# Output-weight product column half by column half, turns inside slots, four low parts on GpSimd

### What does this kernel compute?

```python
ua = oa @ w_out_a[layer]
ub = ob @ w_out_b[layer]
merged = jax.nn.sigmoid(ga) * ua + jax.nn.sigmoid(gb) * ub
h = h + merged @ w_out[layer]
hm = rmsnorm(h, norm_mlp_g[layer])
h = h + jnp.square(jax.nn.relu(hm @ w_up[layer])) @ w_down[layer]
```

### What was edited?

The w_out product is now laid out and done one column half after the other (both row halves of a column half, then the next), where before both column halves were done for one row half first. The slots in the order of use are 8 (`wo` 0,0), 9 (`wo` 0,1), 10 (`wo` 1,0), 11 (`wo` 1,1). The turn of `m` 0 moves between the two halves of slot 7, the turn of `hm` 0 from inside slot 11 to ahead of it, and the first half of slot 10 is done ahead of slot 9. The low parts of slots 7, 9, 11 and 13 are made by GpSimd, and VectorE's other splits move to other steps.

```diff
@@ -1375,8 +1375,8 @@
         return [("turn", x, g, 0)]
 
     steps = halves("ub", 0) + [("half", "ub", 1, 0)] + turn_of("oa", 0) + turn_of("oa", 1) + [("half", "ub", 1, 1)] + halves("ua", 0)
-    steps += [("half", "ua", 1, 0)] + turn_of("m", 0) + [("half", "ua", 1, 1), ("half", "wo", 0, 0)] + turn_of("m", 1)
-    steps += [("half", "wo", 1, 0), ("half", "wo", 0, 1), ("front", "wo", 1, 1)] + turn_of("hm", 0) + [("half", "wo", 1, 1)]
+    steps += [("half", "ua", 1, 0), ("front", "ua", 1, 1)] + turn_of("m", 0) + [("half", "ua", 1, 1), ("half", "wo", 0, 0)] + turn_of("m", 1)
+    steps += [("front", "wo", 1, 0), ("half", "wo", 0, 1), ("half", "wo", 1, 0)] + turn_of("hm", 0) + [("half", "wo", 1, 1)]
     steps += [("front", "up", 0, 0)] + turn_of("hm", 1) + [("half", "up", 0, 0), ("half", "up", 1, 0), ("half", "up", 0, 1), ("half", "up", 1, 1)]
     steps += [("half", "up", 2, 0)] + turn_of("r", 0) + [("half", "up", 2, 1)]
     steps += [("half", "dn", 0, 0)] + turn_of("r", 1) + [("half", "dn", 0, 1)]
@@ -1407,7 +1407,7 @@
     wide = {x: [s.sb(f"f_{x}t{i}", [P, n * P], F32R) for i in range(2)] for x, n in (("oa", KT), ("r", KT))}
     wide["ob"] = wide["m"] = rows.ob
     wide["hm"] = wide["oa"]
-    w_hi_done, w_lo_done, w_used = rows.hi_done, rows.lo_done, s.sem("f_w_used")
+    w_hi_done, w_lo_done, w_used, pool_lo_done = rows.hi_done, rows.lo_done, s.sem("f_w_used"), s.sem("f_pool_lo_done")
     last_loaded = s.sems("f_last_loaded", 2)
     gain_loaded, last_gain_loaded = s.sem("f_gain_loaded"), s.sem("f_last_gain_loaded")
     o_meaned, o_inverted, o_normed = s.sem("f_o_meaned"), s.sem("f_o_inverted"), s.sem("f_o_normed")
@@ -1436,9 +1436,10 @@
         count += not last
         slot_used.append((done, product_no[x, g] + 1) if last else (w_used, count))
 
-    wo = slot_of["wo", 0, 0] + RING2
-    LOW_SPLITS = {("ub", 0, 1): (), ("oa", 1, 0): (5, 6), ("ua", 0, 0): (), ("ua", 0, 1): (8,), ("m", 0, 0): (9,), ("ua", 1, 1): (10,),
-                  ("m", 1, 0): (11, 12), ("wo", 1, 0): (), ("wo", 0, 1): (wo + 1,), ("wo", 1, 1): (wo + 2,), ("up", 0, 0): (wo + 3, wo + 4)}
+    HIGH_SPLITS = {("ua", 1, 0): (), ("m", 0, 0): (10,)}
+    LOW_SPLITS = {("ub", 0, 1): (), ("oa", 1, 0): (5, 6), ("ub", 1, 1): (), ("ua", 0, 0): (), ("ua", 0, 1): (8,), ("ua", 1, 0): (), ("m", 0, 0): (),
+                  ("ua", 1, 1): (10,), ("m", 1, 0): (), ("wo", 0, 1): (12,), ("hm", 0, 0): (), ("wo", 1, 1): (14,), ("hm", 1, 0): (), ("up", 0, 0): (15, 16)}
+    POOL_SPLITS = (7, 9, 11, 13)
 
     def high_part(n):
         return high[n % RING2]
@@ -1448,7 +1449,9 @@
 
     def split_done(n):
 
-        return w_lo_done, n + 1
+        if n in POOL_SPLITS:
+            return pool_lo_done, POOL_SPLITS.index(n) + 1
+        return w_lo_done, n + 1 - len([x for x in POOL_SPLITS if x < n])
 
     def tiles_of(n, part):
 
@@ -1534,7 +1537,8 @@
                 pe.wait_ge(lo_done, turn_no[rows, tiles] + 1)
             if slot == slot_of["dn", 0, 0]:
                 pe.wait_ge(squared, 1)
-            pe.wait_ge(w_lo_done, slot + 1 + (slot == N - 1 and tiles4[0] > 0))
+            low_done, count = split_done(slot)
+            pe.wait_ge(low_done, count + (slot == N - 1 and tiles4[0] > 0))
             x_hi, x_lo = turned_rows(rows, tiles, 0), turned_rows(rows, tiles, 1)
             bank = blocks(bank)
             for k in tiles4:
@@ -1631,7 +1635,7 @@
                     row_norm()
             elif x == "up" and i == 1:
                 rectify(g)
-            for n in splits_behind(at):
+            for n in HIGH_SPLITS[steps[at][1:]] if steps[at][1:] in HIGH_SPLITS else splits_behind(at):
                 split(n)
         last_norm(0)
         last_norm(1)
@@ -1741,6 +1745,9 @@
         pool.tensor_scalar(o_mean[:, :], o_ssum[:, :], 1.0 / P, EPS, ALU.mult, ALU.add).then_inc(o_meaned, 1)
         pool.wait_ge(o_meaned, 1)
         pool.tensor_tensor(o_rstd[:, :], o_mean[:, :], minus_half[:, :], ALU.pow).then_inc(o_inverted, 1)
+        for n in POOL_SPLITS:
+            pool.wait_ge(w_hi_done, n + 1)
+            pool.tensor_tensor(as_in(rows.place(n), low_part(n)), runs_of(rows.place(n)), as_in(rows.place(n), high_part(n)), ALU.subtract).then_inc(pool_lo_done, 1)
         pool.wait_ge(meaned, 3)
         pool.tensor_tensor(rstd[:, 1:2], ssum[:, 2:3], minus_half[:, 0:1], ALU.pow).then_inc(rooted, 1)
 
@@ -1812,7 +1819,7 @@
         return [wide(w, k0, c * BANK) for k0 in (0, 4)]
 
     slots = [x for w in (w_out_b, w_out_a) for c in range(2) for x in product(w, c)]
-    slots += [wide(w_out, k0, c * BANK) for k0 in (0, 4) for c in range(2)]
+    slots += [x for c in range(2) for x in product(w_out, c)]
     slots += [wide(w_up, k0, c * BANK) for k0 in (0, 4) for c in range(2)] + product(w_up, 2)
     for f in range(D_FF // BANK):
         slots += product(w_up, f + 2) if 0 < f < D_FF // BANK - 2 else []
```

### Where does the old version spend its time?

The page is one execution under the profiler, slowest core; times in us unless marked ns, Lnnn a source line. Parts: engine busy times, 40 slices in busy tenths (PEclk is TensorE's granted clock), DMA queues, the critical chain, the costliest instruction groups (busy, mean ns, idle before and its releaser), DMA issues.

```text
span 695.4 us, 11427 instructions; the slowest of 8 cores (687.0 to 695.4 us)
## 1 busy us (share of the span) xinstructions
PE 663.1 (95%) x4504; PEld 628.0 (90%) x4504; DVE 504.0 (72%) x714; ACT 394.2 (57%) x608; POOL 102.1 (15%) x104
## 2 busy tenths in 40 slices
PE   3999979999999999999999999999997999999995
PEld 2999969999999999999999999999996877788884
DVE  4867896666765775676667567765857899999884
ACT  5645554454455555445545545454555886877772
POOL 1220140015004101500420141033011010000000
PEclk9999999999999999999999999999999999999998
DMA  8832212002401410230041022003259899999990
GB/s 243 266 133 72 91 52 102 32 1 89 155 1 39 144 32 1 82 128 4 31 153 33 1 82 102 32 32 121 92 173 332 282 275 320 308 324 319 312 345 34
DMA packets 41269, 93.38 MB, mean 134 GB/s; under 512 B 4720, under 2 KB 18032, under 8 KB 39680
## 3 DMA queue, kind: packets, MB, share of 16 engines
q1 hardware_dynamic: 41216, 92.65, 41.0%
HBM read 87.85 MB, written 0.52 MB: 127 GB/s over the span
## 4 chain that ended last, share of the span: by engine, by line
PE 70%; issue 19%; DVE 5%; DMA 4%; ACT 1%; SPq 0%; POOL 0%; POOLq 0%; ACTq 0%
PE banks L566 8%; PE banks L565 8%; PE banks L567 8%; PE banks L545 8%; PE banks L544 8%; PE banks L546 8%; PE banks L623 3%; DMA w_raw<-in_w_units 3%; PE banks L646 2%; PE banks L604 2%; PE banks L605 2%; DVE w_lo L1000 1%; PE banks L490 1%; DMA x_rows<-in_norm_mix_g 1%; DVE k_stack L1018 1%
## 5 line engine op out<-in xcount | busy, mean ns | idle before, releaser
L565 PE MATMUL banks<-w_lo,hn_hi 128*128 128x256 f32 (+1 forms) x520 | 147.6, 284 | 0.5 <-DVE w_lo L1000 0.5
L566 PE MATMUL banks<-w_hi,hn_lo 128*128 128x256 f32 (+1 forms) x520 | 147.1, 283 | 0.0
L567 PE MATMUL banks<-w_hi,hn_hi 128*128 128x256 f32 (+1 forms) x520 | 147.0, 283 | 0.0
L544 PE MATMUL banks<-hn_hi,w_lo 128*128 128x344 f32 (+1 forms) x384 | 125.3, 326 | 0.0
L545 PE MATMUL banks<-hn_lo,w_hi 128*128 128x344 f32 (+1 forms) x384 | 123.7, 322 | 0.0
L546 PE MATMUL banks<-hn_hi,w_hi 128*128 128x344 f32 (+1 forms) x384 | 123.2, 321 | 0.0
L565 PEld LDWEIGHTS banks<-w_lo,hn_hi 128*128 128x128 f32 (+1 forms) x520 | 97.3, 187 | 1.4 <-issue 0.9
L567 PEld LDWEIGHTS banks<-w_hi,hn_hi 128*128 128x128 f32 (+1 forms) x520 | 97.6, 188 | 0.5
L566 PEld LDWEIGHTS banks<-w_hi,hn_lo 128*128 128x128 f32 (+1 forms) x520 | 97.3, 187 | 0.5
L1000 DVE TENSOR_TENSOR w_lo<-w_raw,w_hi 128x1024 fp32r<-128x1024 f32 x58 | 72.7, 1255 | 14.0 <-ACT w_hi L699 13.7
L544 PEld LDWEIGHTS banks<-hn_hi,w_lo 128*128 128x128 f32 x384 | 72.7, 189 | 0.0
(11 more groups left out here) (222 smaller groups left out, 1442.8 us busy)
## 6 DMA issues: line engine op xcount, KB each, us to landing
hn_raw<-in_w_rows SPq DMA_DIRECT2D x31, 1024.0 KB, 13.3
w_raw<-in_w_units SPq DMA_DIRECT2D x58, 512.0 KB, 4.4
f_raw<-in_w_rows SPq DMA_DIRECT2D x10, 1024.0 KB, 12.8
att<-in_x SPq DMA_DIRECT2D x6, 512.0 KB, 11.5
rope<-rope SPq DMA_DIRECT2D x64, 43.0 KB, 1.9
first_raw<-in_w_rows SPq DMA_DIRECT2D x2, 1024.0 KB, 8.1
rope<-in_w_units SPq DMA_DIRECT2D x3, 512.0 KB, 6.2
mask<-in_w_units SPq DMA_DIRECT2D x3, 512.0 KB, 8.4
```

The lines of the kernel that those rows point to most:

```text
L544: pe.matmul(out, lo(slot, k, P), x_hi, start=(k == 0), stop=False)
L565: pe.matmul(out, x_hi, lo(slot, k % 4, 2 * P), start=(k == 0), stop=False)
L566: pe.matmul(out, x_lo, hi(slot, k % 4, 2 * P), start=False, stop=False)
L567: mm = pe.matmul(out, x_hi, hi(slot, k % 4, 2 * P), start=False, stop=(k == KT - 1))
```

### How fast was the old version?

| | before |
|---|---|
| median of 3 runs | 698.0 us |
| profiled execution, its own time | 697.29 us |
| span in the trace, slowest core (6) | 695.4 us |
| spans of the other cores | 687.0 to 693.7 us |
| TensorE busy | 663.1 us (95%) |
| VectorE busy | 504.0 us (72%) |
| ScalarE busy | 394.2 us (57%) |
| GpSimd busy | 102.1 us (15%) |
| HBM read | 87.85 MB |

### Faster or slower?

The edit cost 1.2% of the run time.

The changed kernel takes 706.17 us (median of 4 runs, 704.46 to 707.77) and the kernel before 698.0 us (694.43, 698.0 and 698.45). All times and ratios here are over executions in which no die was slower than the other, since in some executions of any of these kernels the cores of a die show a lower granted clock and take longer (771.93 us in a fourth execution of the kernel before). The ratio is 1.0125, with a 95% interval of 1.0098 to 1.0151: slower, by 8.2 us between the medians. The profiled execution took 704.46 us, with a span of 702.7 us on its slowest core, core 5.

A forecast was written before the change was run, and what follows sets the result against it. TensorE was taken to set the pace between 560 and 605 us; 2.3 us of waits plus 0.7 us of refill gave 3.0 us, taken as 2 to 2.5 us off 698.0 us: 695.5 us, between 691 and 700 us.

The forecast's parts named there:

- Four splits off VectorE, and GpSimd keeps up: Low-part splits, 560 to 605 us: four of 2.29 us leave VectorE; GpSimd takes about 4.3 us each, starts 6 us apart.
- Each turn has products to hide behind: TensorE's turns and first up slot: half a slot or a slot of products hides waits totalling 2.3 us.
- the refill of the pipe: TensorE's pipe refilling around each joint where it stands still, estimated at 0.7 us in all and counted as saved.
- Part of it may be lost at the end: End of the stage: 2.7 us of slack; TensorE's gain beyond that becomes a wait for transfers, leaving 2 to 2.5 us.
- No work is removed from TensorE, so only waits count: TensorE, 560 to 605 us: its work stays, so the saving is waits plus refill, 2.3 + 0.7 = 3.0 us.
- The way named for the other side: Strongest way to be slower: VectorE and GpSimd slow each other, GpSimd splits take 8 us, TensorE waits twice, 700 us.

### Why was the prediction wrong?

The forecast was 2 to 2.5 us less, 695.5 us in a range of 691 to 700 us. Measured were 706.17 us against 698.0 us, 8.2 us more. Of these, 8.0 us arise in the last stage, which is measured on VectorE from the normalization of the attention rows to the second product with the last gain: 127.0 us before and 135.0 us after.

**The cause.** The four subtractions that moved to GpSimd did not run beside VectorE but in its place. While GpSimd reads SBUF, a VectorE operation with two SBUF inputs stands until GpSimd's instruction has ended, and so for up to 4.4 us. On the slowest core of the changed kernel four VectorE operations were lengthened by 12.1 us in all, more than the 9.2 us of splits taken off the engine, and one of them was followed by the low part of the turned merged rows, for which TensorE then waited 4.3 us. With the four subtractions on GpSimd and the old order of steps kept, the stage was 5.4 us longer than before; with the new order and GpSimd filling the same tiles with zeros, so that it reads nothing, it was 125.3 us in place of 135.0 us.

The Trainium skill, "SBUF — State Buffer", section "Who interferes with whom", says: "A DVE instruction with two SBUF inputs contends with a GpSimd instruction that reads SBUF, not with one that only writes it". Here the trace agrees on both halves: 6.66 us in place of 2.28 us beside a subtraction, 2.28 us beside a fill.

**"Four splits off VectorE, and GpSimd keeps up."** This is the step that failed. The forecast took the four low parts as 9.2 us off VectorE at no cost to it, since it counted the work of each engine by itself; measured were 12.1 us more in what VectorE kept. GpSimd's own length was about right: 4.3 us was estimated, and a GpSimd split that began at 583.75 us ran on for 4.43 us after VectorE's long operation had ended at 584.42 us. The Trainium skill, "GPSIMD Engine Reference", section "Elementwise — side-by-side cycle accounting", gives 4497 ns for an fp32 addition of 2048 elements per partition on GpSimd and 2293 ns on VectorE, and the trace agrees with both for the subtraction (4.43 and 2.28 us). But the first split was expected to end at 575.0 us, before its use; it took 7.26 us because VectorE held it off first, and TensorE waited 0.8 us for it.

**"Each turn has products to hide behind."** The waits that it was to remove, 1.4 us ahead of the first up slot and 0.7 us and 0.2 us at the turns, are gone from the changed kernel. But the order does not remove those at the turns by itself: with it and all splits on VectorE, TensorE still waited 0.6 us at a turn of the merged rows and 1.2 us at the first turn of the hidden rows. The step also left out that slot 10 is now needed ahead of slot 9. In the same kernel TensorE waited 1.6 us for that slot, the stage grew by 1.45 us, and the kernel took 1.0032 of the time before (1.0020 to 1.0043). In these runs the order pays only where VectorE is rid of part of the low parts at no cost: with GpSimd filling in place of subtracting, the stage was 1.8 us shorter in the median, and 2.3 us on the best core. There TensorE's waits fell from 2.3 to 0.3 us. So 2.0 of the 2.3 us that the forecast put on waits came off, and 0.3 of the 0.7 us that it put on the refill of the pipe around them; the size was near for the stage. The whole time of that kernel did not move (ratio 0.9996, 0.9975 to 1.0017), and the condition did not hold in the changed kernel.

**"Part of it may be lost at the end."** The changed kernel had no gain that could be lost. With the fills such a loss shows: on the core with the longest stage, 126.9 us, TensorE waits 1.15 us behind 668 us, where ScalarE waits for transfers before it makes the high parts, and on the best core, 124.8 us, TensorE does not wait there.

**"No work is removed from TensorE, so only waits count."** Nearly right, but a long wait had a price behind it. After 4.3 us without work, the granted clock of TensorE was 0.57 in the mean for 4 us, and nine products took 1.6 us more than at full clock. Of the 8.0 us, 5.7 us are waits and 1.6 us are this; 0.7 us stay open.

**The way named for the other side.** It had the right kind of cause, the two engines slowing each other, but sized it as a slow GpSimd: 8 us for a split and two waits of about 2 us for GpSimd's slots, 700 us. The first GpSimd split did take 7.26 us. But the loss lay with VectorE: 7.2 us of the 8.0 us of waits were for VectorE's results and 0.8 us for GpSimd's.

### What carries over to other kernels?

Before elementwise work moves from VectorE to GpSimd, list what VectorE does meanwhile: where those operations read two SBUF operands and GpSimd reads SBUF too, the move can cost more VectorE time than it frees (12.1 us for 9.2 us here). In a profile such blocking shows as a long busy instruction and not as idle time, so compare single durations of one form, not means or shares. Cutting the GpSimd operation into pieces is no way out by itself: with four pieces for each, VectorE lost 2.6 us and not 12.1 us, but GpSimd was held off instead and TensorE waited 3.7 and 2.5 us for its slots. And a new order of slots should be tried alone, with the engine that really makes them.

### What did the runs show that I had not expected?

- The blocking goes both ways, and which engine is held off is a matter of where the first one starts. On core 5 of the changed kernel, GpSimd's first split began at 570.02 us, inside a VectorE split, and was held off through the next one too; it took 7.26 us. On core 4 it was VectorE's split that was held off (6.70 us), one split earlier, and the second sum of the merged rows kept its 0.69 us. The same program had a stage of 132.23 us there against 135.01 us.
- Equal waits can have a different price. In the new order with all splits on VectorE, TensorE waited 1.6 us for slot 10 on cores 0 and 1 alike. On core 1 the granted clock was 0.50 for 3.4 us soon after, and the stage was 130.05 us; on core 0 it stayed at 1.00, and the stage was 128.50 us.
- A VectorE operation with one operand in PSUM passes freely: 0.67 us for `f_r<-banks,hn_raw` in the middle of a GpSimd split.
- The stage repeats within 0.07 us over the eight cores before (127.03 to 127.10 us), while their spans differ by 8.4 us. One trace of a stage then resolves what whole times resolve only over many runs.
